# A linear-recurrence stage rewritten: GpSimd's work moved to ScalarE and VectorE, one backward scan, merge blocks at the end

### Which function is being tuned?

```
xc = dwconv1d(xb, width 4) + b_conv                 # per channel
for d in (forward, backward):
    r = sigmoid(xc @ w_rg[d] + b_rg[d]);  i = sigmoid(xc @ w_ig[d] + b_ig[d])   # 64-wide blocks
    log_a = -8 * r * softplus(-lam[d]);   a = exp(log_a)
    inp = sqrt(-expm1(2 * log_a)) * (i * xc)
    h[d] = scan over tokens of  h = a * h + inp      # backward: in flipped order
y = (h[forward] + h[backward]) * gelu(yb)
merge gates = sigmoid(u @ w_mg + b_merge)            # two branches
```

### Which lines change?

In `rg_lru`:
- GpSimd only clears a tile. The high half is a ScalarE copy (`high_weight`), the low half a VectorE subtraction (`low_weight`), and i * xc is on VectorE (`input_product`, the backward one in three pieces).
- The second merge block (MG1) of all groups is moved behind the eight rounds; a round has XL, YL and MG0. The last gates come after MG1's third block.
- The convolution's first three taps run over the joint width into a new tile `cv`; the last one goes in four pieces into `xc`.
- The backward halves of r, i, a and q are kept in the order in which one scan can run through them from the end (own tokens, slots in reverse block order, context), so the backward scan is one instruction. Backward sigmoids are written in more pieces (`back_parts`).
- a^2 is a second exponential with twice the scale (`lam[:, 6]`) in place of a product.
- The scans write to q, and y is made in q and `gy`; the store reads `gy`, so that the gelu of m waits for the store of m-2 (`y_out`).
- `root_arguments` and `scans` of a group run in the next round but one of the group's own: root arguments, a low half, then scans, ahead of the convolution; on ScalarE the roots come after the first evacuation of XL.

Outside: the constants kept for the whole kernel shrink from six 128x128 matrices to two; the other four are loaded in `decay_gates` into a tile of their own.

```diff
@@ -518,6 +521,22 @@
     e.tensor_tensor(w.lo[:, slot], w.raw[:, raw], w.hi[:, slot].bitcast(F32), ALU.subtract).then_inc(w.lo_ok[slot], 1)
 
 
+def high_weight(e, w, n, mm_ok, products):
+
+    slot, raw = n % w.slots, n % w.raw_slots
+    e.wait_ge(w.loaded[raw], 16 * (n // w.raw_slots) + 16)
+
+    wait(e, mm_ok, products)
+    e.activation(w.hi[:, slot], w.raw[:, raw], ACT.Copy).then_inc(w.hi_ok[slot], 1)
+
+
+def low_weight(e, w, n):
+
+    slot, raw = n % w.slots, n % w.raw_slots
+    e.wait_ge(w.hi_ok[slot], n // w.slots + 1)
+    e.tensor_tensor(w.lo[:, slot], w.raw[:, raw], w.hi[:, slot].bitcast(F32), ALU.subtract).then_inc(w.lo_ok[slot], 1)
+
+
...
-        JOBS = [(kind, m) for m in range(KT) for kind in range(4)]
+        XL, YL, MG0, MG1 = range(4)
+        JOBS = [(kind, m) for m in range(KT) for kind in (XL, YL, MG0)] + [(MG1, m) for m in range(KT)]
...
+        def back_parts(lo, hi):
+
+
+            got = []
+            if lo < N_CTX:
+                got.append((slice(lo, N_CTX), lambda x: x[:, BACK_CTX + lo:T]))
+            s0, s1 = max(lo, N_CTX), min(hi, OWN_C)
+            if s0 < s1:
+                c0, c1 = s0 // P, s1 // P
+                at = OWN + (OWN_CH - c1) * P
+                got.append((slice(s0, s1), lambda x: in_blocks(x[:, at:at + s1 - s0])[:, ::-1]))
+            if hi > OWN_C:
+                got.append((slice(OWN_C, T), lambda x: x[:, 0:OWN]))
+            return got
...
-            def products(m):
-                for d in range(2):
-                    e.wait_ge(gate_ok, GATES * m + 9 + 3 * d)
-                    e.tensor_tensor(ig[:, d], ig[:, d], xc[:, m % 2], ALU.mult).then_inc(ix_ok, 1)
-
-            AHEAD = w.slots - 1
-            for n in range(AHEAD):
-                split_weight(e, sh, w, n, mm_ok, 0)
-            for n, (kind, m) in enumerate(JOBS):
-                if n + AHEAD < len(JOBS):
-                    split_weight(e, sh, w, n + AHEAD, mm_ok, products_of(n + AHEAD - w.slots))
-                if kind == 3 and m:
-                    products(m - 1)
-            products(KT - 1)
 
         @block.tensor
...
-                if kind == 1 and m:
+                if (kind, m) == (MG1, 2):
+                    gates(KT - 1)
+                if kind == YL and m:
                     gates(m - 1)
-            gates(KT - 1)
...
+                e.tensor_scalar(cv[:], pad[:, 0:CVN], at(P_LRU_CONV, m), at(P_LRU_CONV_B, m), ALU.mult, ALU.add).then_inc(tap, 1)
+                for t in range(1, W_CONV - 1):
+                    e.wait_ge(tap, 3 * m + t)
+                    e.scalar_tensor_tensor(out=cv[:], in0=pad[:, t:t + CVN], scalar=at(P_LRU_CONV + t * KT, m), in1=cv[:], op0=ALU.mult,
+                                           op1=ALU.add).then_inc(tap, 1)
+                t = W_CONV - 1
+                e.wait_ge(tap, 3 * m + t)
+                for dst, src, so_far in zip(compact_windows(xc[:, m % 2]), windows(pad, t), windows(cv)):
+                    e.scalar_tensor_tensor(out=dst, in0=src, scalar=at(P_LRU_CONV + t * KT, m), in1=so_far, op0=ALU.mult,
...
+            def input_product(m, d):
+
+                e.wait_ge(gate_ok, GATES * m + 9 + 3 * d)
+                if d == 0:
+                    e.tensor_tensor(ig[:, 0], ig[:, 0], xc[:, m % 2], ALU.mult).then_inc(ix_ok, 1)
+                    return
+                for tokens, kept in back_parts(0, T):
+                    here = kept(ig[:, 1])
+                    x = xc[:, m % 2, tokens]
+                    if tokens.start == N_CTX:
+                        x = in_blocks(x)
+                    e.tensor_tensor(here, here, x, ALU.mult).then_inc(ix_ok, 1)
+
+            def root_arguments(m):
...
-                    e.tensor_tensor(q[:, d], a[:, d], a[:, d], ALU.mult).then_inc(a2_ok, 1)
...
+                e.tensor_tensor_scan(q[:, 0], a[:, 0], ig[:, 0], 0.0, ALU.mult, ALU.add).then_inc(h_ok, 1)
+                back = lambda x: x[:, 1, ::-1]
+                e.tensor_tensor_scan(back(q), back(a), back(ig), 0.0, ALU.mult, ALU.add).then_inc(h_ok, 1)
+                e.wait_ge(h_ok, m * 2 + 2)
+
+                e.tensor_tensor(q[:, 0, OWN_C:T], q[:, 0, OWN_C:T], q[:, 1, 0:OWN], ALU.add).then_inc(y_step, 1)
                 e.wait_ge(y_step, m * 2 + 1)
-                e.wait_ge(evac, group_no(1, m) + 1)
...
+            for n in range(AHEAD):
+                low(n)
             for m in range(KT):
+                n = 3 * m + AHEAD
+                if m >= 2:
+                    root_arguments(m - 2)
+                low(n)
+                if m >= 2:
+                    scans(m - 2)
                 convolve(m)
+                low(n + 1)
                 if m:
-                    direction(m - 1)
-                    scans(m - 1)
-            direction(KT - 1)
-            scans(KT - 1)
+                    direction(m - 1, 0)
+                    direction(m - 1, 1)
+                    input_product(m - 1, 0)
+                low(n + 2)
+                if m:
+                    input_product(m - 1, 1)
+            m = KT - 1
+            root_arguments(m - 1)
+            low(LAST + AHEAD)
+            scans(m - 1)
+            low(LAST + AHEAD + 1)
+            low(LAST + AHEAD + 2)
+            direction(m, 0)
+            direction(m, 1)
+            low(LAST + AHEAD + 3)
+            input_product(m, 0)
+            input_product(m, 1)
+            low(LAST + AHEAD + 4)
+            root_arguments(m)
+            scans(m)
 
         @block.scalar
         def _(e):
...
+                elif kind == YL:
+                    wait(e, y_out[m % 2], 16 * (m // 2))
...
+            def powers(m):
+                wait(e, y_step, 2 * m)
                 for d in range(2):
                     e.wait_ge(r_ok, m * 2 + d + 1)
                     c = d * KT + m
                     e.activation(a[:, d], r[:, d], ACT.Exp, scale=lam[:, 5, c:c + 1]).then_inc(a_ok, 1)
+                    e.activation(q[:, d], r[:, d], ACT.Exp, scale=lam[:, 6, c:c + 1]).then_inc(a_ok, 1)
                 for d in range(2):
                     c = d * KT + m
...
+            for n in range(AHEAD):
+                high(n)
             for m in range(KT):
-                evacuate(0, m)
+                n = 3 * m + AHEAD
+                evacuate(XL, m, 0)
+                if m >= 2:
+                    roots(m - 2)
+                evacuate(XL, m, 1)
+                high(n)
+                evacuate(XL, m, 2)
+                evacuate(XL, m, 3)
+                high(n + 1)
                 if m >= 2:
                     store(m - 2)
-                evacuate(1, m)
+                evacuate(YL, m)
                 if m:
                     gates(m - 1)
-                evacuate(2, m)
-                evacuate(3, m)
+                evacuate(MG0, m)
+                high(n + 2)
                 if m:
-                    roots(m - 1)
-            gates(KT - 1)
-            store(KT - 2)
-            roots(KT - 1)
-            store(KT - 1)
+                    powers(m - 1)
+            m = KT - 1
+            evacuate(MG1, 0)
+            high(LAST + AHEAD)
+            roots(m - 1)
+            evacuate(MG1, 1)
+            high(LAST + AHEAD + 1)
+            evacuate(MG1, 2)
+            high(LAST + AHEAD + 2)
+            store(m - 1)
+            gates(m)
+            evacuate(MG1, 3)
+            high(LAST + AHEAD + 3)
+            powers(m)
+            evacuate(MG1, 4)
+            high(LAST + AHEAD + 4)
+            evacuate(MG1, 5)
+            roots(m)
+            evacuate(MG1, 6)
+            evacuate(MG1, 7)
+            store(m)
```

More of the change, by code:

```diff
@@ L336, in decay_gates @@
         grow = sb("g_rows", [16, T])
+        sums = sb("g_sums", [P, 4, P])
         ps = ctx.enter_context(nc.psum_tensor("g_ps", [P, 4, 512], F32))
@@ L359, in _ @@
             e.dma_start(mask[:], io["gate_mask"]).then_inc(small_in, 16)
+            e.dma_start(sums[:], io["consts"][:, 2:6]).then_inc(sums_in, 16)
             for i in range(ADA_BLOCKS - ADA_NORM):
@@ L388, in _ @@
             e.wait_ge(gb_ok, 2)
+            e.wait_ge(sums_in, 16)
             for d in range(2):
@@ L870, in _ @@
                 w.load(e, n, io["w_in"][BLOCK_OF[kind] + m])
-                if kind == 3:
+                if kind == MG0:
                     wait(e, gate_ps, GATES * (m - 1))
@@ L951, in _, with low @@
             e.tensor_scalar(lam[:, 5], lam[:, 0], -LRU_C, None, ALU.mult).then_inc(lam_v, 1)
+            e.tensor_scalar(lam[:, 6], lam[:, 0], -2.0 * LRU_C, None, ALU.mult).then_inc(lam_v, 1)
+            def low(n):
+                if n < len(JOBS):
+                    low_weight(e, w, n)
             def convolve(m):
-                e.wait_ge(evac, group_no(0, m, 3) + 1)
+                e.wait_ge(evac, group_no(XL, m, 3) + 1)
                 wait(e, gate_ps, GATES * (m - 1))
-                wait(e, ix_ok, 2 * (m - 1))
+                wait(e, ix_ok, 4 * (m - 1))
@@ L958, in convolve @@
```

(55 more changed lines are left out.)

78 lines of the change are left out of this document (31 added, 47 removed).

### What does the profiler show before the change?

The page is one execution under the profiler, slowest core; times in us unless marked ns, Lnnn a source line. Parts: engine busy times, 40 slices in busy tenths (PEclk is TensorE's granted clock), DMA queues, the critical chain, the costliest instruction groups (busy, mean ns, idle before and its releaser), DMA issues. The chain is left out here.

```text
span 2219.2 us, 27216 instructions; the slowest of 8 cores (2195.6 to 2219.2 us)
## 1 busy us (share of the span) xinstructions
PE 1646.2 (74%) x10350; PEld 1451.5 (65%) x10350; DVE 1377.4 (62%) x2001; ACT 898.8 (41%) x1501; POOL 1000.0 (45%) x613
## 2 busy tenths in 40 slices
PE   6787777777859666665178898888888687787876
PEld 3447666666748555553067887887887586676775
DVE  1542445555427888888435655665656374998886
ACT  3311333333334444444335555554454246333333
POOL 0106444444338666662145655555555131454443
PEclk9888888888979888887579999999999697888887
DMA  7643212221132111100223003012000362444441
GB/s 243 211 137 105 74 64 74 79 79 60 41 118 83 51 54 50 48 29 8 72 76 101 12 11 96 15 41 68 13 15 1 93 209 78 152 152 161 152 162 67
DMA packets 68192, 186.03 MB, mean 84 GB/s; under 512 B 10544, under 2 KB 33200, under 8 KB 64864
## 3 DMA queue, kind: packets, MB, share of 16 engines
q1 hardware_dynamic: 57696, 158.05, 22.6%
q10 hardware_dynamic: 10368, 26.25, 3.3%
HBM read 162.69 MB, written 21.58 MB: 83 GB/s over the span
## 5 line engine op out<-in xcount | busy, mean ns | idle before, releaser
L1306 POOL TENSOR_TENSOR d_am<-d_at,d_level 128x512 fp32r<-128x512 f32 (+1 forms) x224 | 257.8, 1167 | 309.9 <-PE d_ps_x L1398 178.3
L1871 POOL TENSOR_TENSOR m_w_lo<-m_raw,m_w_hi 128x1024 fp32r<-128x1024 f32 x76 | 186.1, 2465 | 254.7 <-ACT m_w_hi L1866 254.5
L1552 DVE TENSOR_TENSOR d_tt<-d_tt,d_ps_x 128x512 fp32r<-128x512 f32 (+1 forms) x192 | 123.8, 651 | 174.1 <-PE d_ps_x L1407 172.7
L619 PE MATMUL p_ps_d<-u_hi,p_w_hi 128*128 128x396 f32 (+3 forms) x640 | 199.9, 312 | 11.4 <-POOL p_w_lo L518 11.4
L619 PE MATMUL p_ps_d<-u_hi,p_w_lo 128*128 128x396 f32 (+3 forms) x640 | 197.4, 308 | 0.0
L619 PE MATMUL p_ps_d<-u_lo,p_w_hi 128*128 128x396 f32 (+3 forms) x640 | 196.5, 307 | 0.0
L921 PE MATMUL l_ps_g<-l_xc,l_wg 128*128 128x512 f32 (+1 forms) x192 | 89.2, 624 | 124.9 <-ACT l_r L1056 124.9
L1714 ACT ACTIVATE d_ut<-d_ps_u 128x512 fp32r<-128x512 f32 (+1 forms) x192 | 107.4, 571 | 183.5 <-PE d_ps_u L1412 176.7
L1709 ACT ACTIVATE d_xs<-d_ps_x 128x512 fp32r<-128x512 f32 (+1 forms) x224 | 124.9, 573 | 118.2 <-PE d_ps_x L1398 97.5
L909 PE MATMUL l_ps_d<-u_hi,l_w_hi 128*128 128x256 f32 (+3 forms) x448 | 137.9, 308 | 21.3 <-POOL l_w_lo L518 15.2
L1407 PE MATMUL d_ps_x<-d_xs,d_ut 128*128 128x256 f32 x720 | 125.2, 299 | 38.0 <-ACT d_xs L1709 37.0
(11 more groups left out here) (330 smaller groups left out, 4925.5 us busy)
## 6 DMA issues: line engine op xcount, KB each, us to landing
m_raw<-in_w_up SPq DMA_DIRECT2D x64, 512.0 KB, 3.5
p_raw<-in_w_in SPq DMA_DIRECT2D x32, 512.0 KB, 3.6
l_raw<-in_w_in SPq DMA_DIRECT2D x32, 512.0 KB, 3.6
m_raw<-in_w_down SPq DMA_DIRECT2D x32, 512.0 KB, 3.5
a_ada_w<-in_w_ada SPq DMA_DIRECT2D x14, 1024.0 KB, 9.2
m_raw<-in_w_merge SPq DMA_DIRECT2D x24, 512.0 KB, 4.7
g_ada_w<-in_w_ada SPq DMA_DIRECT2D x10, 1024.0 KB, 10.4
d_rbt<-decay_scratch SPq DMA_DIRECT2D x60, 128.0 KB, 4.2
```

The source lines that it names most:

```text
L619: mm = e.matmul(ps_d[no % 3][:, 0:width], wt[:, slot, k, :], u[:, k, c0:c0 + width], start=(i == 0), stop=(i == 3 * KT - 1))
L1306: e.tensor_tensor(by_two(am[half][:, l % 2], n), by_two(at[half], n), spread(level_mask[:, s:s + n // 2, l, :]), ALU.mult).then_inc(am_ok[ ...
L1552: e.tensor_tensor(tt[half][:, 0:n], tt[half][:, 0:n].bitcast(F32), of4(ps_x[half])[:, 0:n], ALU.add).then_inc(tt_ok[half], 1)
L1871: e.tensor_tensor(w.lo[:, slot], w.raw[:, slot], w.hi[:, slot].bitcast(F32), ALU.subtract).then_inc(w.lo_ok[slot], 1)
```

### What were the times without the change?

| | |
|---|---|
| median of 3 runs | 2220.73 us (2220.53 to 2248.31) |
| the profiled execution: span | 2219.2 us, the slowest of 8 cores (2195.6 to 2219.2) |
| what lies around the span | not recorded for this execution; the median is 1.5 us above its span |
| busy share of the span | PE 74%, DVE 62%, POOL 45%, ACT 41% |
| the changed stage | about 644 to 1084 us |

### Faster or slower?

Change in run time: -2.3%.

| | before | changed |
|---|---|---|
| median of the runs | 2220.63 us | 2192.71 us (2166.76 to 2239.69) |
| ratio to before, 95% interval | | 0.9768 (0.9749 to 0.9788) |
| the profiled execution, slowest core | 2219.2 us | 2167.1 us |
| last product of the stage, from the stage's start | 439.9 us | 391.4 us |

The changed kernel is 2.3% faster: 0.9768 of 2220.6 is 2169 us, where 2166 was forecast. The median of the changed kernel stands higher because two of its four runs were disturbed; ratios leave such runs out, and where an experiment has no ratio only one of its runs was undisturbed, and its time is given.

A forecast was written before the change was run, and what follows sets the result against it. VectorE and its one wait for ScalarE's powers were taken to bound the 54.6 us round. Rounds give about 49 us, the start 22, tail and lost overlap give back 16: 55 less, 2166 us, range 2146 to 2212.

The forecast's parts named there:

- the prediction's own signs of being wrong: Rounds not 41 to 46 us, longer waits ahead of gelu or low half, other stages moving more than 2 us.
- The rival that VectorE stays slow: VectorE's long times don't come from GpSimd and stay: rounds of 58.4 us, 2285 us in all; chance 0.05.
- the table load hides most, 0.4 is paid: Ahead of gelu on ScalarE: of the 2.1 us wait for the store to land, only 0.4 us adds to the round.
- S: The moment a channel group's last product ends on VectorE; the round's offsets count from it.
- the walk: The round's loop of waits, step by step as offsets from S, ending at 43.2 us against 54.6 before.
- The start: Stage's beginning up to the first S: 730.9 against 752.96, 22 us won.
- my bound of 1.48: Convolution on VectorE: each of three taps on the joint width, 1313 wide, costs at most 1.48 us.
- The tail: Stage's end: sixth S to seventh 41.9 us, seventh to eighth 40.3; with the lost overlap it gives back 16.
- Full rate in the gates: TensorE holds its full rate in the gates: some 2.2 us a round, 15 us less in all, 2151; chance 0.12.
- TensorE the bound: Idle time leaves TensorE at its lower clock for whole rounds: 49 to 51 us each, 2207 to 2220; chance 0.09.
- The drain: Each ScalarE table switch adds about 1.38 us of drain: rounds 5.5 us longer, 2211 in all; chance 0.03.
- Nothing gained because of a missed wait: A missed wait, such as a late store or an extra table, eats the rounds' gain: 2212 to 2225; chance 0.09.

The follow-up runs named there:

- the kernel with four edits: Changed kernel with product stored from q, low half behind scans, merge block ahead of gates, squared decay as a product: median 2096.33 us, ratio 0.9436.

### Why was the prediction right, and where a step missed?

The time (2169 by the ratio, 2166 forecast) and the mechanism hold. One step of the loop failed, two terms were mis-sized, and the other steps of the round stand within a few tenths of a microsecond. That the time came out within 3 us is in part luck: the stage gave 6.4 less than forecast, and 3.6 came back outside it. Two of the prediction's own signs of being wrong showed, a longer wait ahead of gelu and more than 2 us outside the stage.

**What bound the kernel** held. VectorE's times were GpSimd's doing: all of them fell to the quiet ones of the earlier trace rows with GpSimd silent, and rose again with the splits alone put back, wherever a split ran beside them. The input products, moved with them, made no difference. The rival that VectorE stays slow is out.

**The failed step: "the table load hides most, 0.4 is paid".** The store's landing was known (1.7 us), but I let the gelu's table load run during it. In the trace the load itself stands behind that wait: 1.82 after S in place of 0.45. The gelu ends at S + 3.5, not 2.5, the first sigmoid is at 4.8, not 3.8. Taking the landing out moved the table load to S + 0.45. From there the walk keeps its distance: tanh ends at 28.1 (26.8), root arguments at 29.8 (28.4), high half 33.6 (32.4), low half 34.8 (33.7), S at 44.2 (43.2). Five rounds carry 5.5 us of the 6.4 by which the stage fell short of the forecast (48.5 for 54.9). The start and the tail carry the other 0.9. The rest of the kernel gave 3.6, where I allowed 0 +- 1. It isn't tied to an edit, as the narrower load of constants wasn't tried alone.

**The start** came out at 22.3 (22 forecast) by errors that cancel, and that is luck. The first matmul comes 8.5 us after the stage's start, not 7.3. The first block is faster, 16.6 to its last evacuation and not 17.4. From there to the first gates 24.8 us pass, not 23.0. The gates, at 7.5, and what follows to the first S take 36.7, not 39.1.

**Terms.** A 1313-wide tap takes 1.60, above my bound of 1.48, a tenth more than the 1280-wide rows said. Whether the width does it or the shifted columns wasn't tried. It is covered. Backward scan 2.80 (2.82), low half 1.23 (1.22), products 1.49 and 1.62 (1.44), table loads 1.28: as forecast. VectorE's sum is 26.5 (27.5). From the first sigmoid to TensorE's next block 9.13 us pass (8.73 before, and 0.2 allowed for the four more activations).

**The tail** took 43.6 and 39.8 (41.9 and 40.3 forecast; the terms given for the second add up to 40.2). It gives back 17.4, 16 forecast. In the first of these, 1.5 us is there by the tanh already (28.3 for 26.8).

**The other rivals.** *Full rate in the gates:* only the first gates had it, 7.5 us, as the earlier trace rows had it; the next six take 9.9 to 10.3. It shows in the kernel with four edits, in most rounds, where TensorE hardly idles ahead of them. That idle was the reason given against it; it points the right way there, but doesn't by itself decide the clock. *TensorE the bound:* no, it is busy 31.9 of 44.2 at a mean clock of 0.85, at 1.00 from the merge block to the tanh. *The drain:* a switch with nothing to wait for takes 836.49 to 837.78, 1.29 us. The Trainium skill (ScalarE: Activation LUTs, "What ACT_TABLE_LOAD costs") puts another 1.38 us of drain on it; by that a round would be 5.5 us longer, and the trace disagrees at each of the three switches of a round that follow an activation. The fourth has 1.8 us ahead of it, and taking out the landing reduced that to 0.45. *Nothing gained because of a missed wait:* partly true in kind, a tenth of it in size.

**What I didn't say** is what the change left lying. Its loop of waits holds four parts that need not be there, and my walk had each of them as a line of its own: the landing, a low half of no use to the scans, the merge block behind the gates, two exponentials in place of products that fit into a wait. Together they are 12.7 of 44.3 us. The forecast priced the path and did not ask which of its links belong there.

### What carries over to other kernels?

When the engine that bound a stage gets faster, as here, the time can be set by the loop of waits behind it; write that loop as offsets from one event, and ask of each link whether it is needed there. In an in-order queue an instruction costs its own wait too: a 1.2 us subtraction ahead of the scans cost 3.6. Work in the idle time of a waiting engine (the square on VectorE) is free, even if it looks like more work, while a second exponential on the engine that is waited for is not.

### What did the runs show of the hardware?

- A function whose wait is for a DMA had its table load behind that wait: in the changed kernel the load starts 1.8 us after S, with 10.87 us of idle time before it.
- VectorE and GpSimd slow each other by up to about the length of the other's instruction: scans go from 2.8 to 4.9 us and sums from 0.42 to 2.4 beside a split, splits from 2.4 to 4.8 beside a scan.
- The granted clock in the gates differs from kernel to kernel and from round to round. In the changed kernel it drops to 0.50, the lower of its two levels (1.2 of 2.4 GHz), during TensorE's 12.24 us of idle time, is still there when the gates begin and rises to 1.00 within them, which makes 0.68 on average. In the kernel with four edits it is 1.00 or 0.81 in the gates, after 2.38 us of idle time in either case.
- The gates' length moves with it, 7.3 us at 1.00, 8.8 at 0.78 and 10.2 at 0.68. So a saving elsewhere in the round returned more than itself (2.3 for 1.4 us of landing) and an added cost less (0.8 for 1.8). Why the gates take 8.8 us in one round and 10.3 in the next of the same kernel stays open.
